# The last gate block of an encoder step in two halves of 72 columns, and the sample rows picked one output half later

## What was changed

Gate block 7 gets two units of its own in PSUM instead of one. Its 8 matmuls over 144 columns become 8 over columns 0 to 71 and 8 over columns 72 to 143, and the sigmoid, the multiply, the add and the store are made for each half. `pick_sample` moves behind the first half of output 4, and the transpose of the normalised sample moves from the place before the fifth matmul of `average(3)` to the place before its seventh.

```diff
--- before.py
+++ after.py
@@ -54,7 +54,7 @@
 
 TILES = [0, P] + [NEAR + t * P for t in range(NT - 2)]
 H_PARTS = [slice(0, 1), slice(1, 2), slice(2, 4), slice(4, 6), slice(6, 8)]
-Y_PARTS = [slice(0, 2), slice(2, 4), slice(4, 6), slice(6, 7), slice(7, 8)]
+Y_PARTS = [slice(0, 2), slice(2, 4), slice(4, 6), slice(6, 7)]
 PIECES = ((True, 0, 0, 256), (False, 0, 256, 256), (False, 256, 512, 512))
 BAND = 2 * P
 
@@ -84,7 +84,7 @@
 
 PAIRS = [("sub", 2, 1, 1), ("mix0", 0, 0, 2), ("mix1", 1, 0, 2), ("mix2", 2, 0, 2), ("mix3", 3, 0, 2), ("own", 4, 1, 1), ("subs", 5, 1, 0),
          ("ple0", 4, 1, 2), ("ple1", 5, 1, 2), ("ple2", 0, 1, 2), ("ple3", 1, 1, 2),
-         ("gate0", 2, 0, 0), ("gate1", 3, 0, 0), ("gate2", 4, 0, 0), ("gate3", 5, 0, 0), ("gate4", 0, 0, 0)]
+         ("gate0", 2, 0, 0), ("gate1", 3, 0, 0), ("gate2", 4, 0, 0), ("gate3", 5, 0, 0), ("gate4", 0, 0, 0), ("gate5", 1, 0, 0)]
 BANKS = [(name, i % 2, 0 if name[0] == "z" else 1, taken) for i, (name, taken) in enumerate(
     [("r0", 0), ("r1", 0), ("r2", 0), ("v0a", 1), ("v0b", 1), ("za0", 1), ("v0s", 1), ("va", 2), ("za1", 1),
      ("t0a", 1), ("t0b", 1), ("o0", 1), ("ta0a", 1), ("ta0b", 1), ("za2", 1), ("oa0", 1),
@@ -350,6 +350,7 @@
         merged_a, merged_b = mk.sem("merged_a"), mk.sem("merged_b")
         mix_squared, last_squared, h_scaled, h_ready = (mk.sem(n) for n in ("mix_squared", "last_squared", "h_scaled", "h_ready"))
         ple_squared, ple_ready = mk.sem("ple_squared"), mk.sem("ple_ready")
+        last_gate = mk.sem("last_gate")
         gate_ready, gated, y_ready, y_out = (mk.sem(n) for n in ("gate_ready", "gated", "y_ready", "y_out"))
 
 
@@ -413,6 +414,8 @@
 
         def in_pair(unit, j):
             return pair.at(unit)[:, (j % 2) * NOWN:(j % 2 + 1) * NOWN]
+
+        HALVES = (slice(0, NOWN // 2), slice(NOWN // 2, NOWN))
 
         def gate_at(j):
             unit = "gate4" if j == KT - 1 else f"gate{j // 2}"
@@ -522,9 +525,12 @@
             for n, these in enumerate(Y_PARTS):
                 sp.wait_ge(y_ready, n + 1)
                 sp.dma_start(yT[:, these, :], y[:, these, :]).then_inc(y_out, 16)
+            for n, half in enumerate(HALVES, len(Y_PARTS)):
+                sp.wait_ge(y_ready, n + 1)
+                sp.dma_start(yT[:, KT - 1, half], y[:, KT - 1, half]).then_inc(y_out, 16)
             sp.wait_ge(stored, 16 * (4 + BH))
             sp.wait_ge(vT_stored, 16 * BH)
-            sp.wait_ge(y_out, 16 * len(Y_PARTS))
+            sp.wait_ge(y_out, 16 * (len(Y_PARTS) + len(HALVES)))
 
         @program.tensor
         def _(pe):
@@ -909,10 +915,10 @@
             turn_own(3)
             turn_v(3)
             average_own()
+            merge_part(4, range(AG))
             pick_sample()
-            merge_part(4, range(AG))
             merge_part(6, range(AG))
-            average(3, [(4, turn_normed_sample)])
+            average(3, [(6, turn_normed_sample)])
             for j in OUTS_FIRST:
                 merge_part(j, range(AG, KT - 1))
             turn_normed_last()
@@ -930,8 +936,15 @@
             gate_first()
             gate(1)
             add_squares("plesum", ple_square, ple_added, KT // 2, 0, (0,))
-            for j in (3, 5, 6, 7):
+            for j in (3, 5, 6):
                 gate(j)
+            wait_block(pe, "gate7")
+            for n, half in enumerate(HALVES):
+                pair.free(pe, f"gate{4 + n}")
+                for k in range(KT):
+                    last = pe.matmul(pair.at(f"gate{4 + n}")[:, half], block("gate7")[:, k, :],
+                                     h[:, k, half], start=(k == 0), stop=(k == KT - 1))
+                last.then_inc(last_gate, 1)
 
         @program.scalar
         def _(act):
@@ -1176,6 +1189,9 @@
                 wait_used(act, f"gate{these.stop - 1}")
                 values = both(f"gate{n}") if n < 3 else gate_at(these.start)
                 act.activation(gates[:, these, :], values, ACT.Sigmoid).then_inc(gate_ready, 1)
+            for n, half in enumerate(HALVES):
+                act.wait_ge(last_gate, n + 1)
+                act.activation(gates[:, KT - 1, half], pair.at(f"gate{4 + n}")[:, half], ACT.Sigmoid).then_inc(gate_ready, 1)
 
         @program.gpsimd
         def _(pool):
@@ -1572,6 +1588,11 @@
                 dve.tensor_tensor(gates[:, these, :], gates[:, these, :], ple[:, these, :], ALU.mult).then_inc(gated, 1)
                 dve.wait_ge(gated, n + 1)
                 dve.tensor_tensor(y[:, these, :], gates[:, these, :], h[:, these, :], ALU.add).then_inc(y_ready, 1)
+            for n, half in enumerate(HALVES, len(Y_PARTS)):
+                dve.wait_ge(gate_ready, n + 1)
+                dve.tensor_tensor(gates[:, KT - 1, half], gates[:, KT - 1, half], ple[:, KT - 1, half], ALU.mult).then_inc(gated, 1)
+                dve.wait_ge(gated, n + 1)
+                dve.tensor_tensor(y[:, KT - 1, half], gates[:, KT - 1, half], h[:, KT - 1, half], ALU.add).then_inc(y_ready, 1)
 
 
 # ---- launch: eight cores. The host reorders only; tables hold constants of the shapes. ----
```

## The program it belongs to

```python
def diff_out(o, subln_g, layer):          # ob: RMS norm of each head
    o = rms_norm(o, subln_g, SUBLN_EPS) * (1.0 - lambda_init(layer))
...
mix = concat([oa * silu(za), ob * silu(zb)]) @ w_out          # 1024 x 1024
h = x + rms_norm(mix, post_g)
y = h + sigmoid(h @ w_gate) * rms_norm(p @ w_ple, ple_g)      # w_gate 1024 x 1024
```

## Where the time went without the edit

| what | value |
|---|---|
| time, median of 3 runs | 224.12 us (223.84 to 224.65) |
| profiled execution, its own time | 223.59 us |
| span of its slowest core | 221.8 us (all cores 219.9 to 221.8) |
| granted TensorE clock | 0.998 to 1.000 of full speed |
| TensorE busy | 214.7 us, 97% of the span |
| VectorE, ScalarE, GpSimd busy | 51%, 36%, 28% of the span |
| chain that ended last | TensorE 88%, transfers 4%, ScalarE 3%, others less |

### One profiled run, no edit

One profiled execution on the slowest core, in us unless ns is written; L12 is line 12 of the kernel. 1 busy time (PEld: TensorE's weight loads), 2 busy tenths in 40 slices (PEclk: granted clock), 3 DMA queues, 4 the chain that ended last, 5 costly groups with the idle time before them and its releaser, 6 DMA issues.

```text
span 221.8 us, 3856 instructions; the slowest of 8 cores (219.9 to 221.8 us)
## 1 busy us (share of the span) xinstructions
PE 214.7 (97%) x1573; PEld 197.9 (89%) x1573; DVE 112.8 (51%) x213; ACT 80.1 (36%) x161; POOL 61.8 (28%) x46
## 2 busy tenths in 40 slices
PE   8889899999999999999999999999999999999994
PEld 2479898999979998988989988998999979999994
DVE  1258994896458041338301058945511943138383
ACT  3379944602142105135531027410321541226051
POOL 2337930499308003905704003500000000030000
PEclk9999999999999999999999999999999999999999
DMA  6899996677787600020602047153495169995002
GB/s 105 200 351 292 339 235 205 188 188 265 211 227 199 239 0 1 3 95 0 219 0 71 24 122 261 11 194 108 141 267 202 59 194 286 305 318 200 0 21 86
DMA packets 15010, 35.66 MB, mean 161 GB/s; under 512 B 2816, under 2 KB 7168, under 8 KB 14864
## 3 DMA queue, kind: packets, MB, share of 16 engines
q1 hardware_dynamic: 14992, 35.41, 53.2%
HBM read 34.08 MB, written 1.44 MB: 160 GB/s over the span
## 4 chain that ended last, share of the span: by engine, by line
PE 88%; DMA 4%; ACT 3%; SPq 2%; POOL 1%; issue 0%; DVE 0%; POOLq 0%
PE wide L533 13%; PE wide L534 13%; PE wide L535 13%; PE bank L559 7%; PE wide L803 7%; PE wide L559 7%; PE wide L826 4%; DMA x_first<-xT 4%; PE wide L616 3%; PE bank L639 3%; PE wide L815 3%; PE bank L595 2%; PE wide L776 2%; PE bank L628 2%; ACT x_hi L955 1%; ACT early L959 1%
## 5 line engine op out<-in xcount | busy, mean ns | idle before, releaser
L533 PE MATMUL wide<-x_hi,w_hi 128*128 128x384 f32 (+1 forms) x208 | 68.9, 331 | 2.6 <-DVE x_lo L1257 1.5
L534 PE MATMUL wide<-x_lo,w_hi 128*128 128x384 f32 (+1 forms) x208 | 66.3, 319 | 0.0
L535 PE MATMUL wide<-x_hi,w_lo 128*128 128x384 f32 (+1 forms) x208 | 66.2, 318 | 0.0
L533 PEld LDWEIGHTS wide<-x_hi,w_hi 128*128 128x128 f32 x208 | 39.2, 189 | 6.3 <-issue 2.5
L534 PEld LDWEIGHTS wide<-x_lo,w_hi 128*128 128x128 f32 x208 | 39.3, 189 | 0.0
L535 PEld LDWEIGHTS wide<-x_hi,w_lo 128*128 128x128 f32 x208 | 39.1, 188 | 0.0
L1187 POOL TENSOR_TENSOR w_lo<-w_raw,w_hi 128x1024 fp32r<-128x1024 f32 x8 | 20.6, 2575 | 36.7 <-ACT w_hi L944 36.5
L559 PEld LDWEIGHTS bank<-x_gained,w_raw 128*128 128x128 f32 x128 | 16.3, 190 | 1.8 <-issue 1.5
L559 PE MATMUL bank<-x_gained,w_raw 128*128 128x144 f32 x128 | 17.3, 288 | 0.0
L1249 POOL TENSOR_TENSOR tail<-tail 128x288 f32<-128x288 f32 x2 | 1.6, 794 | 54.8 <-ACT tail L1028 54.8
L559 PEld LDWEIGHTS wide<-x_gained,w_raw 128*128 128x128 f32 x128 | 15.9, 190 | 0.3
(11 more groups left out here) (216 smaller groups left out, 329.6 us busy)
## 6 DMA issues: line engine op xcount, KB each, us to landing
w_raw<-w_in SPq DMA_DIRECT2D x24, 512.0 KB, 5.9
w_raw<-w_out SPq DMA_DIRECT2D x6, 512.0 KB, 10.1
w_raw<-w_gate SPq DMA_DIRECT2D x6, 512.0 KB, 8.3
w_raw<-kb_cache SPq DMA_DIRECT2D x4, 512.0 KB, 5.7
w_raw<-vb_cache SPq DMA_DIRECT2D x4, 512.0 KB, 6.6
x_first<-xT SPq DMA_DIRECT2D x2, 520.0 KB, 8.4
x_middle<-xT SPq DMA_DIRECT2D x2, 520.0 KB, 11.7
early<-xT SPq DMA_DIRECT2D x2, 520.0 KB, 14.2
```

What stands on the lines that cost most here:

```text
L533: pe.matmul(out, hi, x_hi[:, k, columns], start=start, stop=False)
L534: pe.matmul(out, hi, x_lo[:, k, columns], start=False, stop=False)
L535: return pe.matmul(out, lo, x_hi[:, k, columns], start=False, stop=stop)
```

## On the chip

Change in run time: +0.75%.

The changed kernel took 226.11 us against 224.06 us: 1.0075 times the time of before, 95% interval 1.005 to 1.010. That lies outside the range, above it. One of its six executions took 248.97 us, with two cores of one die at a granted clock of 0.85; such slow executions, which the kernel before has too, count in the medians given here but in no ratio and no average, so a ratio is not the quotient of the two medians. The same kernel was timed once more later, beside other runs of the kernel before: 224.98 against 223.96 us, 1.0052 (1.0035 to 1.0069). Slower is certain; how much is known only as 0.5 to 0.75%, with the intervals 0.35 to 1.0%.

What follows compares the result with a forecast made beforehand. TensorE was taken to bound the kernel where the change acts. The split's 1.5 us, less 0.25 at the end, 0.7 for the pick and 0.15 for the average, gave 0.4 us slower: 224.5 us, between 223.4 and 225.1.

Steps and rivals of the forecast that it cites:

- TensorE's time reaches the end: Last four gate blocks: 64 passes run back to back in 8.00 us, so any TensorE gain or loss moves the end.
- The split costs 1.5 us: Gate block 7: 32 passes at the weight loads' pace of 0.11 us take 3.5 us instead of 2.0.
- The end gives 0.25 us back: Behind block 7: halved sigmoid and VectorE steps and a shorter last matmul save about 0.25 us in all.
- The moved pick gives 0.7 us: At the pick: an output half in front covers the wait for o_b and the cold start, saving 0.6 to 0.8 us.
- a better-packed average another 0.15: Around the transpose of the normalised sample: the average packs better, saving about 0.15 us.
- The strongest case for the other side: Block 7: weight loads hide behind 72 columns, the split costs nothing, time near 223.2 us; faster was given 0.21.

## Review

### Why the prediction was wrong, and where it was right

The kernel became 0.5 to 0.75% slower (226.11 us against 224.06 when first timed, 224.98 against 223.96 the second time); forecast were 224.5 us, with a change of at most 0.3% as the likeliest case. The range up to 225.1 us holds the second time and misses the first by 1.0 us. The step that failed is the gain from the moved pick, put at 0.85 us in all and measured at 0.29; and the sum had no term for one more block of instructions to fetch.

**The main cause.** The last gate block's 16 passes over 144 columns became 32 passes over 72, each with a load of 128x128 float32 weights, and a pass over 72 columns takes as long as that load. The trace shows 3.54 us for the 32 passes (0.111 us each) against 1.96 us for 16 (0.1225 each); the whole gate stretch went from 16.00 to 17.62 us on every core. With only the matmuls of that block put together again, and the halved sigmoid, halved store and moved pick kept, the kernel took 223.93 us, level with before (0.9997, interval 0.9973 to 1.0021). That program is also short enough to fetch no further block of instructions; but with the split kept and that fetch moved well ahead of the last store the time was still 1.005 times that of before (1.0031 to 1.0069), so the split is what costs. With 64 instead of 128 weight columns and the same 72 streamed columns, a pass fell to 0.0675 us, so it was the load and no fixed cost of a matmul.

The Trainium skill, "TensorE: Matmul & The Clock Gate", section "LDWEIGHTS (loading the stationary operand)", gives a weight load as its column count divided by 1.2, in nanoseconds. By that, 128 columns take an estimated 107 ns and 64 columns 53; the measured 111 ns agrees with the first, and in the run with 64 columns the streamed columns (0.061 us by half of 0.1225) were the longer of the two.

**TensorE's time reaches the end: right.** It was said that whatever TensorE gains or loses here moves the end. In the traces the stretches that the change touches add up to 0.95 us more, and the average span of all cores grew by 1.0 us (222.1 against 221.1 us) with the instruction fetch moved forward, where no store was seen late. The stretch between the two places of the change, from the first ple matmul to the first gate matmul, was 13.62 us in every kernel.

**The split costs 1.5 us: right.** It measured 1.62 us. The estimate came from two weight loads for matmuls over only 16 columns, 0.11 us each; so few rows were enough, because they showed the load with the stream taken out of the way.

**The end gives 0.25 us back: right.** The time from the last weight load to the last VectorE operation's end fell from 1.23 to 0.95 us. It does so only because the first half's steps run under the second half's matmuls: with block 7 in one piece and only its end in halves the same stretch took 1.42 us.

**The moved pick gives 0.7 us, and a better-packed average another 0.15: wrong.** This is the step that failed. The two together gave 0.29 us: the stretch from the transposes of the normalised heads to the first ple matmul went from 10.12 to 9.83, and with pick and transpose put back and the halves kept it was 10.11 again. Part of the miss is in the sum itself. From the start of the wait for `o_b` to the end of the picking passes the kernel before takes 0.84 us (180.93 to 181.77 in its chain); less two plain passes of 0.1225 that leaves 0.6, so 0.7 was more than those rows could give. The rest is the mechanism. The prediction took the wait for `o_b` and the cold start of the two picking passes as a loss that goes away when other work is put in front. The wait went, but the change of array width stayed and now comes twice. Chain of waits of the kernel before, and under it the timeline of the weight loads after the change (L803 and L809 are the output halves, L639 the average, L760 the sample's transpose, L752 the pick):

```profile
181.77 2.16 PE wide L803 x16
183.93 0.89 PE bank L639 x8
184.82 0.20 PE wide L760
185.02 1.09 PE bank L639 x8
```
```profile
180.92 1.03 PEld L809 LDWEIGHTS wide<-z,w_raw 128*128 128x128 f32 x8 [0.20 <-issue]
...
182.09 0.19 PEld L752 LDWEIGHTS bank<-o_b,pick_sb 128*64 128x64 f32 x2
182.46 1.03 PEld L809 LDWEIGHTS wide<-z,w_raw 128*128 128x128 f32 x8 [0.17 <-issue]
```

The first full-width load behind matmuls of 32 or 64 weight columns starts 0.17 to 0.20 us late. That the width does it, and not the change of tile, is borne out by the run that gave block 7 weights of 64 columns: there its first load, behind full-width ones, started 0.14 us after the load before it had ended, and with 128 columns 0.07 us before. Before, the pick stood between the 32-column matmuls of `average_own` and the full-width ones, so there was one such return to full width, 2.16 us for 16 passes where the pace gives 1.96. Now there are full-width passes on both sides of the pick, so there are two: 1.18 us for 8 passes, twice, where the pace gives 0.98. The picking passes took 0.36 us, not 0.245. The average with the sample's transpose in it took 0.89 + 0.20 + 1.09 = 2.18 us before and 1.34 + 0.20 + 0.64 = 2.18 after, and the 24 passes behind it 2.94 and 3.00: no gain at all from moving the transpose.

With 0.29 in place of 0.85 the prediction's own sum would have been about 0.95 us slower, 225.0 us, which is what the second timing and the trace's stretches give.

**What the sum left out.** The change lengthens TensorE's program past another block of instructions: 13 packets on the instruction queue instead of 12, 16 KB each by the page's 0.21 MB. Where that packet moved together with the last store, the store landed late by up to 1.2 us: on two of eight cores in one profile of the changed kernel and on four of eight in another, and on no core where the packet came earlier. That the packet holds up the store is the likely reading; no run brought it about at will. The time is that of the slowest core, so one late core can set it. How much of the first timing's 2.05 us this explains stays open: moving the fetch ahead of the stores left the time at 1.005 (1.0031 to 1.0069) against 1.0052 (1.0035 to 1.0069) without it, and an attempt to put the fetch on the last store of the kernel before missed the store. The first timing stands out in two ways: the average span of all cores was 222.6 us against 222.2 in the second timing and 222.1 with the fetch moved ahead, and its slowest core lay 1.6 us above that average where the others' lay 1.0 to 1.1. Late stores on some cores would do both, but only one of its executions was profiled.

The Trainium skill, "Runtime: NRT & Kernel Launch", section "Instruction fetch mechanics", has instructions fetched in blocks of 16 KiB and calls the cost of a block's boundary mostly hidden. The packets' size agrees; at the end of the changed kernel, on six of sixteen profiled cores, the block stood beside a last store that landed 0.8 to 1.2 us late.

**The strongest case for the other side,** that the weight loads hide behind 72 columns and the time is 223.2 us, did not come about: they hid behind 144 columns and stood out at 72.

### What to carry to other kernels

Before splitting a matmul's streamed columns to finish its first part earlier, put the pace of a weight load beside the pace of the columns: here 0.111 us against 0.1225 for 144 columns, so halving the columns nearly doubled the block (1.96 to 3.54 us) to win 0.28 us behind it. A short operation with narrow weights cost a return to full width (0.2 us) in both places where it stood here, so filling the wait in front of it gave back less than the wait that the trace shows. When a program grows, look for one more packet on the instruction queue and for what it falls on.

### What the runs showed of the hardware that was not expected

- 16 passes of TensorE more brought one more instruction packet (13 instead of 12), and its time is not fixed: in the same kernel it moved 1.5 to 1.9 us after the first weight load of block 7 on some cores and 4.8 to 5.4 us on others. Why is open.
- A packet that comes after the last instruction may not be free either: with small matmuls held back to the end, the device time exceeded the slowest core's span by 2.27 us on average, where the kernel before has 1.79, and by 2.8 in the one execution with 64 weight columns. Whether the packet is the cause was not tested.
- A store of 36 KB in rows of 288 bytes landed in 1.5 us where 72 KB in rows of 576 bytes took 1.6: halving the last store is worth 0.1 us.
